# A feed-forward whose gate and up products are made of seven block products, with a separate loop for the down product

## What was changed

Ten of the eleven groups make gate and up in another way. The weights of a group (1024 x 256) and the activations (1024 x 1032) are each cut into four blocks of half the contraction, half the hidden columns or half the tokens. Seven products of sums and differences of blocks (Winograd's form of Strassen's product) take the place of eight block products. A block product is 4 steps of the contraction x 3 parts x 2 chunks of 258 columns, so 24 matmuls. VectorE makes the sums of the weight blocks (`sums`) in each group and the sums of the activation blocks once (`term`), and adds the products out of PSUM (`take`). The gated rows of a tile go to memory (`a_rows`), and the down product runs in a loop of its own behind the groups, with the rows read back and split there. Group 0 keeps the old way, and the stage that ends the layer keeps the last down product.

```diff
+HALF, QUARTER, KH = TOK // 2, TOK // 4, KD // 2
+BLOCKS = 7
+B_TERM = KH * HALF
+AT_T1, AT_T2, AT_RING = 0, B_TERM, 2 * B_TERM
+AT_T4 = AT_RING + 2048
+REST_COLUMNS = AT_T4 + B_TERM
...
+        b11, b21 = ([at_lo(t, k) for t in (T.hh, T.hl)] for k in range(2))
+        t3, b22 = ([at_hi(t, k) for t in (T.hh, T.hl)] for k in range(2))
+        moving = [b11, t2, t1, b21, t3, b22, t4]
+        ring = [[four(t[:, AT_RING + 512 * s:AT_RING + 512 * s + 512]) for t in (T.wh, T.wl)] for s in range(4)]
+        ring += [[four(own[:, at + TOK * r:at + TOK * r + 512]) for r in range(2)] for at in (0, 2 * TOK, HALF)]
+        a_block = [[feed.raw[b][:, KH * k:KH * k + KH, P * m:P * m + P] for m in range(2) for k in range(2)] for b in range(2)]
+        s1, s2 = ([four(raw_d[:, 1024 * b + 512 * n:1024 * b + 512 * n + 512]) for b in range(2)] for n in range(2))
+        s4 = [four(accf[:, (2 + b) * TOK + HALF:(2 + b) * TOK + HALF + 512]) for b in range(2)]
+        standing = [[a_block[b][0], s2[b], s1[b], a_block[b][1], a_block[b][2], s4[b], a_block[b][3]] for b in range(2)]
+        place_of = ((0, 1, 2), (3, 2, 1))
+        in_pair = (0, 1, 2, 0, 1, 2, 1)
...
+        a_rows = nc.dram_tensor(name + "a_rows", [FT, P, TOK], F32, kind="Internal").ap()
+        a_out = [sem(f"a_out{t}") for t in range(2)]
+        a_raw = [[raw_d[:, 0:TOK], T.sqsum[:]], [gate[:, 0:TOK], conv[:]]]
+        CHUNKS = GROUPS - 1
...
-                def load_d(g):
-                    sp.wait_ge(lo_d, g)
-                    sp.dma_start(raw_d.rearrange("p (j m) -> p j m", j=2),
-                                 wd[bass.ds(g, 1), :, :, :].rearrange("a p j m -> p (a j) m")).then_inc(in_d, 16)
+                def load_blocks(b, g):
+                    i = g - 1
+                    sp.wait_ge(block_lo, 2 * BLOCKS * i - 2 * BLOCKS + BLOCKS * b + BLOCKS)
+                    sp.dma_start(feed.raw[b], feed.w[b][:, :, bass.ds(256 * g, 256)]).then_inc(landed[b], 16)
+
+                def store_a(t, g):
+                    if isinstance(g, int) and g == 0:
+                        sp.wait_ge(multiplied, t + 1)
+                        sp.dma_start(a_rows[t], conv[:]).then_inc(a_out[t], 16)
+                    else:
+                        sp.wait_ge(multiplied, 3 * g + 1 + t)
+                        sp.dma_start(a_rows[bass.ds(2 * g + t, 1), :, :].rearrange("a p n -> p (a n)"), conv_of[t]
+                                     ).then_inc(a_out[t], 16)
+
+                def load_down(n, r):
+                    sp.dma_start(raw_down[r].rearrange("p (j m) -> p j m", j=2),
+                                 wd[bass.ds(n, 1), :, :, :].rearrange("a p j m -> p (a j) m")).then_inc(in_d[r], 16)
+
+                def load_a(n, r):
+                    for t in range(2):
+                        sp.dma_start(a_raw[r][t], a_rows[bass.ds(2 * n + t, 1), :, :].rearrange("a p n -> p (a n)")
+                                     ).then_inc(in_a[r], 16)
+
+                def load_chunk(n, r):
+                    sp.wait_ge(a_ready, 2 * n - 2)
+                    load_a(n, r)
+                    sp.wait_ge(lo_d, n - 1)
+                    load_down(n, r)
...
-                with sp.Fori(0, GROUPS - 1) as g:
-                    load_d(g)
-                    feed.load(sp, g + 1)
-                load_d(GROUPS - 1)
-                sp.wait_ge(x_out, 16 * NX)
+                feed.load(sp, 1)
+                store_a(0, 0)
+                store_a(1, 0)
+                for b in range(2):
+                    load_blocks(b, 2)
+                with sp.Fori(3, GROUPS) as g:
+                    for t in range(2):
+                        store_a(t, g - 2)
+                        load_blocks(t, g)
+                for g in (GROUPS - 2, GROUPS - 1):
+                    if g == GROUPS - 1:
+                        sp.wait_ge(block_lo, 2 * BLOCKS * CHUNKS)
+                        load_a(0, 0)
+                        load_down(0, 0)
+                        load_down(1, 1)
+                    for t in range(2):
+                        store_a(t, g)
+                for t in range(2):
+                    sp.wait_ge(a_out[t], 16 * GROUPS)
+                sp.wait_ge(kept, 2 * GROUPS)
+                load_a(1, 1)
+                with sp.Fori(0, (GROUPS - 3) // 2) as i:
+                    for r in range(2):
+                        load_chunk(2 * i + 2 + r, r)
+                load_chunk(GROUPS - 1, 0)
...
+                def block_high(w, i, s):
+
+                    n = 2 * i + w
+                    if isinstance(n, int) and n == 0:
+                        if s < 4:
+                            act.wait_ge(made[s // 2], 1)
+                        elif s < 6:
+                            act.wait_ge(term_lo1, 1)
+                        else:
+                            act.wait_ge(term_lo, 2)
...
+                        act.wait_ge(block_made, BLOCKS * n - BLOCKS + s + 1)
+                    if s in (1, 2, 4, 5):
+                        act.wait_ge(summed, 4 * n + {1: 3, 2: 1, 4: 2, 5: 4}[s])
+                    else:
+                        act.wait_ge(landed[w], 16 * i + 32)
+                    act.activation(ring[s][0], standing[w][s], ACT.Copy).then_inc(block_hi, 1)
...
+                def block_low(w, i, s):
+                    pool.wait_ge(block_hi, BLOCKS * (2 * i + w) + s + 1)
+                    pool.tensor_tensor(ring[s][1], standing[w][s], ring[s][0], ALU.subtract).then_inc(block_lo, 1)
...
+                def block_product(w, i, s):
+
+                    pe.wait_ge(block_lo, BLOCKS * (2 * i + w) + s + 1)
+                    p, (w_hi_s, w_lo_s), (h, l) = place_of[w][in_pair[s]], ring[s], moving[s]
+                    for k in range(KH):
+                        for n, (a, x) in enumerate(((w_hi_s, h), (w_hi_s, l), (w_lo_s, h))):
+                            for q in range(2):
+                                ins = pe.matmul(T.ps[:, 2 * p + q, 0:QUARTER], a[:, k, :],
+                                                x[:, k, QUARTER * q:QUARTER * q + QUARTER],
+                                                start=s < 3 and k == 0 and n == 0, stop=k == KH - 1 and n == 2,
+                                                skip_group_check=s >= 3)
+                    ins.then_inc(block_made, 1)
...
+                def down(n, r):
+                    pe.wait_ge(lo_d, n + 1)
+                    pe.wait_ge(a_ready, 2 * n + 2)
                     for m in range(KD):
                         if m >= 2:
-                            pe.wait_ge(collected, KD * g + m - 1)
+                            pe.wait_ge(collected, KD * n + m - 1)
+                        elif isinstance(n, int) and n == 0:
+                            pe.wait_ge(taken, 11 * CHUNKS - 1 + m)
+                        else:
+                            pe.wait_ge(collected, KD * n - 1 + m)
...
-                with pe.Fori(1, GROUPS) as g:
-                    tile0(g)
-                    pe.wait_ge(gate_in, 2 * g + 1)
-                    down(g - 1, 2 * g + 1)
-                    pe.wait_ge(collected, KD * g - 1)
-                    hidden(2, g)
-                    pe.wait_ge(collected, KD * g)
-                    hidden(3, g)
-                pe.wait_ge(gate_in, 2 * GROUPS)
-                pe.wait_ge(multiplied, 2 * GROUPS)
+                group(0)
+                with pe.Fori(1, CHUNKS) as i:
+                    group(i)
+                down(0, 0)
+                with pe.Fori(0, CHUNKS // 2 - 1) as i:
+                    for r in range(2):
+                        down(2 * i + 1 + r, 1 - r)
+                down(CHUNKS - 1, 1)
...
+                def term(n):
+
+                    if n == 2:
+                        dve.wait_ge(term_sum, 1)
+                    elif n == 3:
+                        dve.wait_ge(term_sum, 3)
+                    lo0, hi0, lo1, hi1 = at_lo(T.acc, 0), at_hi(T.acc, 0), at_lo(T.acc, 1), at_hi(T.acc, 1)
+                    out, a, b = ((lo0, hi0, lo0), (hi0, hi1, hi0), (hi1, hi1, lo0), (lo1, lo1, hi1))[n]
+                    dve.tensor_tensor(out, a, b, ALU.subtract).then_inc(term_sum, 1)
...
+                def sums(w, i, parts=range(4)):
+                    n = 2 * i + w
+                    a11, a12, a21, a22 = a_block[w]
+                    for part in parts:
+                        if part == 0:
+                            dve.wait_ge(landed[w], 16 * i + 32)
+                            dve.tensor_tensor(s1[w], a21, a22, ALU.add).then_inc(summed, 1)
+                        elif part == 1:
+                            dve.tensor_tensor(a21, a11, a21, ALU.subtract).then_inc(summed, 1)
+                        elif part == 2:
+                            dve.wait_ge(summed, 4 * n + 1)
+                            dve.tensor_tensor(s2[w], s1[w], a11, ALU.subtract).then_inc(summed, 1)
+                        else:
+                            dve.wait_ge(summed, 4 * n + 3)
```

(220 more changed lines are left out.)

200 lines of the change are left out of this document (115 added, 85 removed).

## The computation

```python
def conv_ffn(h, w_gate, w_up, w_conv, b_conv, w_down, buf):
    g = h @ w_gate
    g, new_buf = causal_dwconv(g, w_conv, buf)
    a = jax.nn.gelu(g + b_conv) * (h @ w_up)
    return a @ w_down, new_buf
...
            h = rmsnorm(x, norm_ffn_pre[layer])
            buf0 = state_ffn_conv[layer] if sample else jnp.zeros((Bn, FFN_CONV - 1, D_FF), x.dtype)
            f, buf_new = conv_ffn(h, w_ffn_gate[layer], w_ffn_up[layer], w_ffn_conv[layer], b_ffn_conv[layer],
                                  w_ffn_down[layer], buf0)
            ffn_b.append(buf_new)
            x = x + rmsnorm(f, norm_ffn_post[layer])
```

## Baseline

| quantity | value |
|---|---|
| time, median of 3 runs | 2851.34 us (2847.26 to 2855.43) |
| span of the profiled execution | 2849.4 us |
| TensorE (PE) busy | 2738.2 us, 96% |
| VectorE (DVE) busy | 1529.2 us, 54% |
| ScalarE (ACT) busy | 922.1 us, 32% |
| GpSimd (POOL) busy | 529.6 us, 19% |
| instructions | 49034 |

### One profiled run, no edit

One profiled execution on the slowest core, in us unless ns is written; L12 is line 12 of the kernel. 1 busy time (PEld: TensorE's weight loads), 2 busy tenths in 40 slices (PEclk: granted clock), 3 DMA queues, 4 the chain that ended last, 5 costly groups with the idle time before them and its releaser, 6 DMA issues. The chain is left out here.

```text
span 2849.4 us, 49034 instructions
## 1 busy us (share of the span) xinstructions
PE 2738.2 (96%) x20082; PEld 2641.8 (93%) x20082; DVE 1529.2 (54%) x2419; ACT 922.1 (32%) x1718; POOL 529.6 (19%) x281
## 2 busy tenths in 40 slices
PE   8999989899999999999898999988999999999997
PEld 7999978799999999999797888878999999999996
DVE  4077367576444444444843677775764444444436
ACT  5226534453111111111523666564521111111113
POOL 1212133003222222221001121210032222222210
PEclk9999979999999999999999999999999999999998
DMA  5111121233111111111412131243321111111103
GB/s 186 45 41 32 31 61 33 78 98 101 45 44 44 44 44 44 44 51 37 121 45 71 60 95 62 74 173 111 105 88 45 44 44 44 44 45 58 44 0 121
DMA packets 183743, 185.12 MB, mean 65 GB/s; under 512 B 10501, under 2 KB 168965, under 8 KB 183520
## 3 DMA queue, kind: packets, MB, share of 16 engines
q1 hardware_dynamic: 183604, 183.22, 20.7%
HBM read 150.90 MB, written 32.57 MB: 64 GB/s over the span
## 5 line engine op out<-in xcount | busy, mean ns | idle before, releaser
L1379 DVE TENSOR_TENSOR acc<-acc,ps 128x1032 f32<-128x1032 f32 x144 | 177.1, 1230 | 231.9 <-PE ps L132 231.9
L132 PE MATMUL ps<-midlo,rest0wh 128*128 128x344 f32 x984 | 209.2, 321 | 0.0
L132 PE MATMUL ps<-mix_out1lo,rest1wh 128*128 128x344 f32 x984 | 209.0, 321 | 0.0
L132 PE MATMUL ps<-midhi,rest0wl 128*128 128x344 f32 x984 | 208.6, 320 | 0.0
L132 PE MATMUL ps<-mix_out1hi,rest1wh 128*128 128x344 f32 x984 | 208.6, 320 | 0.0
L132 PE MATMUL ps<-midhi,rest0wh 128*128 128x344 f32 x984 | 208.5, 320 | 0.0
L132 PE MATMUL ps<-mix_out1hi,rest1wl 128*128 128x344 f32 x984 | 208.5, 320 | 0.0
L1940 PE MATMUL ps<-mix_in0hi,in0wh 128*128 128x344 f32 x600 | 196.6, 328 | 3.3 <-DVE mix_in0lo L1770 2.8
L1940 PE MATMUL ps<-mix_in0hi,in0wl 128*128 128x344 f32 x600 | 192.3, 320 | 0.0
L1940 PE MATMUL ps<-mix_in0lo,in0wh 128*128 128x344 f32 x600 | 192.3, 320 | 0.0
L132 PEld LDWEIGHTS ps<-midhi,rest0wl 128*128 128x128 f32 x984 | 165.6, 188 | 0.0
(11 more groups left out here) (526 smaller groups left out, 6593.0 us busy)
## 6 DMA issues: line engine op xcount, KB each, us to landing
wraw<-in_w_ffn_gate SPq DMA_DIRECT2D x22, 1024.0 KB, 5.3
wraw<-in_w_ffn_up SPq DMA_DIRECT2D x22, 1024.0 KB
wraw<-in_w_ffn_down SPq DMA_DIRECT2D x22, 1024.0 KB, 4.8
wraw<-x_scratch SPq DMA_DIRECT2D x96, 172.0 KB, 2.9
x_scratch<-acc SPq DMA_DIRECT2D x72, 172.0 KB, 3.0
wraw<-in_w_in_even SPq DMA_DIRECT2D x24, 512.0 KB, 4.0
wraw<-in_w_in_odd SPq DMA_DIRECT2D x24, 512.0 KB, 4.1
sr_values<-in_cache_v SPq DMA_DIRECT2D x16, 512.0 KB, 6.7
```

The source lines that it names most:

```text
L132: ins = pe.matmul(ps[:, 3 * r + c, 0:CH], w, h[:, c * CH:(c + 1) * CH], start=first and n == 0, stop=last and n == 2)
L1379: dve.tensor_tensor(a, a, region(T.ps, m % 2), ALU.add).then_inc(collected, 1)
```

## Measured

Change in run time: -1.3%.

The changed kernel takes 2812.62 us (median of 4 runs, 2811.07 to 2817.79) against 2851.74 us before (4 runs): a ratio of 0.9866, 95% interval 0.9852 to 0.988, or 39 us less. A second set of runs, beside the kernel before on its chip, gave 0.9852 (0.9835 to 0.987). The profiled execution took 2813.36 us.

The account below looks back on a forecast made before the run. The prediction took TensorE to bound the kernel where the change acts. From 2851 us it took 90 for shorter matmul work and added 28 for the joints and 14 for stalls: about 2803 us, range 2775 to 2835.

Parts of the forecast that it names:

- The cost of a short matmul: Gate and up products: a matmul of 258 columns costs 107.5 + 14 = 121.5 ns, the 14 ns a fixed addition.
- Stalls inside the loop: In the loop's groups: VectorE steps stretched beside GpSimd's subtractions stall TensorE 0.7 us a group, 14 us.
- The waits added at the joints: Before group 0's convolution and at the change to the down loop: added time of 14 us a layer, 28 us.
- 7 us a layer: Loop start: two activation sums, about 2.5 us each, and first sums and takes, some 2 us more.
- some 4 us: Change to the down loop: last take, multiplication and two splits leave TensorE idle this long.
- The 3 us of waiting for the rows that the second chunk reads back: Change to the down loop: rows read back for the second chunk add another 3 us.
- VectorE as the bound: In the loop: fourteen SBUF-only steps stretch 2 us, VectorE needs 50 us a group; about 2970 us; slower overall 0.08.
- 90 less 14: Loop gain: 4.5 us a group over 20 groups, 90 us, against 14 us allowed for stalls.

## Looking back

### Why the prediction was right, and where two of its terms were not

The forecast was 2803 us, in a range of 2775 to 2835, faster at 0.87; 2812.6 us was measured. **The main cause is the one it named:** TensorE bounds the feed-forward, and seven block products of short matmuls take less of it than eight. In the loop, for each group, 336 matmuls at 122.9 ns (41.3 us) replaced 288 at 157.9 ns (45.5 us), with TensorE busy 99% of the time. Over the whole loop, the gaps and the half clock set aside, this saves 41 us a layer, 82 us in all. Of these the kernel kept 39, because VectorE's work at both ends of the loop left TensorE without work.

- **The cost of a short matmul (estimated 121.5 ns) held.** A row of 34 matmuls without a pause took 4.11 us, 121 ns each; with the small waits of the loop it was 122.9 ns. The old matmul was read a little too low: the 636 in 100 us, from which 157.2 ns came, count matmuls that only overlap the stretch, and by their starts it is 157.9 ns. The Trainium skill, "TensorE: Matmul & The Clock Gate", section "Wait — 56ns, not 53.3ns?", says that back-to-back matmuls take their columns at 1.2 GHz exactly while the clock is low, and a small fixed time more at 2.4 GHz. The trace agrees in kind, 215 ns at half clock (258 columns at 1.2 GHz) and 121 ns at full clock; the addition here is 13 ns where the page has about 2.5.
- **Stalls inside the loop (allowed 0.7 us a group) were that size:** some 2 ns between those two figures, on each of 336 matmuls, are 0.7 us.
- **The waits added at the joints, the two ends of the loop (28 us), were the step that failed.** The gaps were 3.2 + 1.5 + 1.2 + 4.0 us at the start of the loop and 8.1 us at the head of the down loop, 18 us a layer and 36 us in all. At the start the forecast had 7 us a layer, for two activation sums and the first weight sums and takes. The two sums took 4.5 us, within their price; but VectorE also makes a third sum there (2.3 us) and low parts of the sums (3.4 us each for two of them), which had no term. For the head of the down loop it had "some 4 us", for the last take, multiplication and two splits of the gated rows into high and low parts. It was 8.1 us, because the second split met a subtraction of GpSimd and took 5.52 us in place of 1.23. With GpSimd's subtraction held back until the split was done, and nothing else changed, the split took 1.23 us, the gap 3.85 us and the kernel 2805.1 us. The forecast had seen this stretching in the loop and did not apply it to the joints.
- **The half clock was left out.** Three of the gaps were followed by half clock, 17 us of it in each layer, some 4 of them while TensorE still stood idle. By the starts of the matmuls that ran at that pace it costs about 6 us a layer, 1.6 + 2.6 + 1.7 us more than they take at full clock. With the gaps filled by idle matmuls 4 us a layer came back and the rest turned into waiting for VectorE.
- **The 3 us of waiting for the rows that the second chunk reads back did not show, and yet exist.** They lay hidden in the gap of 8.1 us. With the first split moved ahead of the last takes the kernel took 2803.3 us; that gap was gone, and TensorE waited 2.3 us behind the rows of the second chunk.
- **VectorE as the bound did not come.** The forecast's way to 2970 us was that all SBUF-only steps of VectorE in a group, fourteen by its count, stretch by 2 us beside GpSimd's work. VectorE was busy 70% of the loop and waited for TensorE. Of its fifteen steps with two SBUF operands in a group, five were stretched by 1.0 to 1.1 us and one by 0.4 us, beside subtractions of 1.5 us in the mean. The Trainium skill, "SBUF — State Buffer", section "Who interferes with whom", says that a VectorE instruction with two SBUF inputs and a GpSimd instruction that reads SBUF block each other, whichever is later waiting, and that one with a single SBUF input, outside the two-port modes, does not contend. The trace agrees: a sum with two SBUF operands that began during a subtraction took 1.78 us in place of 0.68 and ended 0.55 us after it, one that began before the subtraction kept its 0.68 us, and the takes, with one operand in PSUM, stayed at 687 ns. The first step of the convolution, with one SBUF tensor, took 1.75 us in place of 0.75 when it began during a subtraction; whether it runs in a two-port mode no run here shows.

The sum by layer: 41 us saved over the whole loop, small waits inside it included, less 18 us of gaps and 6 us of half clock, is 17 us; the feed-forward stage with the gap in front of it gained 17 us. Two layers make 34 of the 39 us. The other 5 us lie in stages that the change doesn't touch (the attention took 4 us less in this trace). Outside the feed-forward stages seven profiled executions of changed kernels, with the same code there, lie up to 9 us apart; 5 us is no more than that, and where they come from isn't settled. The forecast, 48 us of gain where 39 were measured, came near in part by luck: its joints were 20 us too small, half clock included, and against this stood a loop 6 us better than allowed (82 us in place of 90 less 14) and these 5 us.

### What to carry to other kernels

A block product with fewer multiplications saves its share of TensorE's time in the steady loop; price it with the spacing of matmuls at the new width, not with the column count. Then walk through the first and the last turn of the loop engine by engine, add up the serial steps that feed TensorE there, and look at what the other engine that shares SBUF does at that moment: one order, given to an engine that nobody waited for, was worth 5 us a layer. A gap of some microseconds can also cost half clock behind it (6 us a layer here), and filling a gap or closing it can uncover a wait that lay beneath.

### What was not expected of the hardware

- A subtraction of 1032 columns on VectorE took 5.52 us beside one of GpSimd that took 4.87 us: it ended 1.1 us after GpSimd's did, as if it had stood until then and run its 1.23 us behind it. In the loop a sum that began 0.4 us after a subtraction had begun took 1.78 us, and one that began 0.18 us before it 0.68 us.
- The addition to a matmul's columns is gone at half clock: 215 ns for 258 columns at 1.2 GHz, but 121 ns at 2.4 GHz, where the columns alone would be 107.5 ns. So half clock made these matmuls 1.8 times as long, not twice.
- After idle times of 3.2 and 4.0 us half clock followed, and after those of 1.2 and 1.5 us in the same kernel full clock went on. In between both happened: with the gaps filled by idle matmuls, the idle time of 3.1 us before the second block product was followed by half clock in the first layer and by full clock in the second.
